# Six of the seven w_in blocks by casting transfers issued by GpSimd, with the pre-norm weight moved from w_in to x

## What was changed

Only the first block (ZQ) still goes through staging buffers and casts. The other six are written to `win` directly, as bf16, by two casting transfers each (`w(nb)`, 1 MB read per transfer), which POOL issues between its computations: ZK and SV as soon as the second of the four ZQ chunks has landed, the others later. TensorE waits for a whole block instead of for its chunks. The multiplication by the pre-norm weight goes to x: VectorE multiplies both halves of the first four transposed tiles while it takes them out of PSUM (ScalarE's half is gone), and POOL multiplies the later ones in place of its cast. SyncE's later loads wait for the landing of SU and of RG.

```diff
@@ sp_program
-            for c in range(4):
-                w_chunk(ZK, c)
-            for c in range(4):
-                w_chunk(SV, c)
             e.dma_start(out=gln[:], in_=gvec_d[:, 1024:1536]).then_inc(d_c["ld_gln"], 16)
-            for c in range(4):
-                w_chunk(SU, c)
-            for c in range(4):
-                w_chunk(ZV, c)
-                rope_load(4 + c)
+            e.wait_ge(d_w[SU], 32)
             plain("wsT", wsT_d.rearrange("p g n -> p (g n)"))
...
-            for c in range(4):
-                w_chunk(RG, c)
-            for c in range(4):
-                w_chunk(SG, c)
+            for c in range(4):
+                rope_load(4 + c)
+            e.wait_ge(d_w[RG], 32)
+            xT_load(4)
             for k in range(4, 8):
                 plain(("wout", k), w_out_v[:, k, :])
-            xT_load(4)
@@ pe_program, z
-                    if pos == 0 and k % 2 == 0:
+                    if pos == 0 and nb == ZQ and k % 2 == 0:
                         e.wait_ge(wd, W_AT[nb, k // 2])
                         e.wait_ge(wa, W_AT[nb, k // 2])
+                    if pos == 0 and nb != ZQ and k == 0:
+                        e.wait_ge(d_w[nb], 32)
@@ act_program (the casts of the other blocks go as well)
-                e.activation(out=win[:, k, nb * 512:(nb + 1) * 512], in_=stg[i][:, 512:1024], func=AF.Identity, scale=gT[:, k:k + 1]).then_inc(wa, 1)
+                e.activation(out=win[:, k, nb * 512:(nb + 1) * 512], in_=stg[i][:, 512:1024], func=AF.Copy).then_inc(wa, 1)
...
-            def xta(pos):
...
-                e.activation(out=A[sl(pos)][:, 4:8, :], in_=gx[:, 4:8, :], func=AF.Copy).then_inc(act_s["xta"], 1)
@@ dve_program (the casts of the other blocks go as well)
-            def xtd(pos):
+            def xtd(pos, n):
...
-                e.tensor_copy(out=A[sl(pos)][:, 0:4, :], in_=gx[:, 0:4, :]).then_inc(dve_s["xtd"], 1)
+                if pos == 0 and n == 0:
+                    e.wait_ge(d_c["ld_gT"], 16)
+                e.wait_ge(pe_s["xt"], 2 * pos + n + 1)
+                e.tensor_tensor(out=A[sl(pos)][:, 4 * n:4 * n + 4, :], in0=gx[:, 4 * n:4 * n + 4, :],
+                                in1=gT[:, 4 * n:4 * n + 4].unsqueeze(2).to_broadcast([128, 4, 128]), op=ALU.mult).then_inc(dve_s["xtd"], 1)
@@ pool_program
+            def w(nb):
+                for i in range(2):
+                    src = w_in.rearrange("(k p) n -> p k n", p=128)[:, 4 * i:4 * i + 4, nb * 512:(nb + 1) * 512]
+                    e.dma_start(out=win[:, 4 * i:4 * i + 4, nb * 512:(nb + 1) * 512], in_=src).then_inc(d_w[nb], 16)
...
-                e.tensor_copy(out=flat(A[sl(pos)][:]), in_=xst[:]).then_inc(pool_s["xt"], 1)
+                e.tensor_tensor(out=A[sl(pos)][:], in0=xst[:].rearrange("p (k n) -> p k n", k=8), in1=gT[:].unsqueeze(2).to_broadcast([128, 8, 128]),
+                                op=ALU.mult).then_inc(pool_s["xt"], 1)
...
             chain(0)
+            e.wait_ge(d_stg[SLOT_OF["w", ZQ, 1]], 16)
+            w(ZK)
+            w(SV)
...
             chain(3)
+            w(SU)
...
+            kr(0)
+            kr(1)
+            w(ZV)
+            kr(2)
+            kr(3)
+            w(RG)
             lnr(0)
             lnr(1)
+            w(SG)
```

More of the change, by code:

```diff
@@ L84 @@
 NSTG = 7
-STG_NAMES = ([("w", nb, c) for nb in W_BLOCKS[:5] for c in range(4)] + ["wsT"]
-             + [("w", nb, c) for nb in W_BLOCKS[5:] for c in range(4)])
+STG_NAMES = [("w", ZQ, c) for c in range(4)] + ["wsT"]
 PLAIN_NAMES = [("wout", k) for k in range(4, 8)] + [("wple", k) for k in range(2)] + ["wsTs"]
-SLOT_OF = {n: i % NSTG for i, n in enumerate(STG_NAMES)}
-SLOT_OF.update({n: (1 + i) % 4 for i, n in enumerate(PLAIN_NAMES)})
+SLOT_OF = {("w", ZQ, c): c for c in range(4)}
+SLOT_OF["wsT"] = 5
+SLOT_OF.update({n: i % 4 for i, n in enumerate(PLAIN_NAMES)})
 SLOT_LIST = [[n for n in STG_NAMES + PLAIN_NAMES if SLOT_OF[n] == i] for i in range(NSTG)]
 SLOT_USE = {n: j + 1 for names in SLOT_LIST for j, n in enumerate(names)}
[L92 to L95, removed]
+W_AT = {(ZQ, c): c + 1 for c in range(4)}
+PLAIN_AT = {n: 5 + (i // 2) for i, n in enumerate(PLAIN_NAMES[:6])}
 def prompt_tiles(pos):
@@ L186, in build_program @@
         pe_s = sems("pe", "xt z_su z_sv z_sg z_q z_k z_v z_rg qkt sc u o sgu mxt out x1t gate ple si so su7 tout tple tx1 tgate")
-        act_s = sems("act", "sq xta wa vb sv su sg g2 qk sbf mx dump x1 th so lsq tsq tx1a tth")
+        act_s = sems("act", "sq wa vb sv su sg g2 qk sbf mx dump x1 th so lsq tsq tx1a tth")
         dve_s = sems("dve", "ident xtd wd rotq rotk st6 mv svn vx sc S gst gmv ot mixa d x1 x1b th y vm km s1 sgb wsT wsTs td tx1 tx1b tg ty")
@@ L194, in build_program @@
         d_st = [st.enter_context(nc.semaphore("d_st%d" % i)) for i in range(5)]
+        d_w = {nb: st.enter_context(nc.semaphore("d_w%d" % nb)) for nb in W_BLOCKS[1:]}
         d_wo = [st.enter_context(nc.semaphore("d_wo%d" % i)) for i in range(2)]
@@ L362, in xT_load @@
             def xT_load(pos):
[L363 to L366, removed]
+                if pos > 4:
                     e.wait_ge(pool_s["xt"], pos - 4)
@@ L506, in xtr @@
                     if pos >= 2:
-                        e.wait_ge(dve_s["xtd"] if n == 0 else act_s["xta"], pos - 1)
+                        e.wait_ge(dve_s["xtd"], 2 * pos + n - 3)
                     for k in range(4 * n, 4 * n + 4):
@@ L514, in z @@
                     if pos < 4:
-                        e.wait_ge(dve_s["xtd"], pos + 1)
-                        e.wait_ge(act_s["xta"], pos + 1)
+                        e.wait_ge(dve_s["xtd"], 2 * pos + 2)
                     else:
@@ L623, in ple @@
                         if pos == 0 and n == 0:
-                            e.wait_ge(wd if k == 0 else wa, 31)
+                            e.wait_ge(wd if k == 0 else wa, 7)
                         m = e.matmul(out=gb(pg(pos) + n), lhsT=PT[sl(pos)][:, k, :], rhs=wple[:, k, n * 512:(n + 1) * 512], start=(k == 0), stop=(k == 1))
@@ L919, in w_cast @@
                 i, k = SLOT_OF["w", nb, c], 2 * c + 1
-                if nb == ZQ and c == 0:
-                    e.wait_ge(d_c["ld_gT"], 16)
                 e.wait_ge(d_stg[i], 16 * SLOT_USE["w", nb, c])
-                e.activation(out=win[:, k, nb * 512:(nb + 1) * 512], in_=stg[i][:, 512:1024], func=AF.Identity, scale=gT[:, k:k + 1]).then_inc(wa, 1)
+                e.activation(out=win[:, k, nb * 512:(nb + 1) * 512], in_=stg[i][:, 512:1024], func=AF.Copy).then_inc(wa, 1)
             def plain(name, dst, scale):
@@ L937, in sq @@
                 e.activation(out=flat(QK[sl(pos)][:]), in_=X[sl(pos)][:], func=AF.Square, accum_out=ssq(pos)).then_inc(act_s["sq"], 1)
-            def xta(pos):
-                g0 = 2 * (pos % 2)
-                gx = GG[:, g0 * 512:(g0 + 2) * 512].rearrange("p (k n) -> p k n", k=8)
-                e.wait_ge(pe_s["xt"], 2 * pos + 2)
-                e.activation(out=A[sl(pos)][:, 4:8, :], in_=gx[:, 4:8, :], func=AF.Copy).then_inc(act_s["xta"], 1)
             def vb(pos):
@@ L1016, in act_program @@
             sq(0)
-            xta(0)
             for c in range(4):
@@ L1021, in act_program @@
                 sq(p)
[L1022 to L1027, removed]
             sv(0)
@@ L1030, in act_program @@
             sv(1)
-            w_cast(SU, 1)
             qk(1)
-            w_cast(SU, 2)
-            w_cast(SU, 3)
             sv(2)
@@ L1037, in act_program @@
             sv(3)
-            w_cast(ZV, 0)
-            w_cast(ZV, 1)
-            w_cast(ZV, 2)
             qk(3)
@@ L1043, in act_program @@
             su(1)
-            w_cast(ZV, 3)
             su(2)
             su(3)
-            w_cast(RG, 0)
             vb(0)
-            w_cast(RG, 1)
             vb(1)
-            w_cast(RG, 2)
             sbf(0)
-            w_cast(RG, 3)
             vb(2)
-            w_cast(SG, 0)
             sbf(1)
             vb(3)
-            w_cast(SG, 1)
             sbf(2)
-            w_cast(SG, 2)
             g2(0)
-            w_cast(SG, 3)
             g2(1)
@@ L1150, in w_cast @@
                 i, k = SLOT_OF["w", nb, c], 2 * c
-                if nb == ZQ and c == 0:
-                    e.wait_ge(d_c["ld_gT"], 16)
                 e.wait_ge(d_stg[i], 16 * SLOT_USE["w", nb, c])
-                e.tensor_scalar(out=win[:, k, nb * 512:(nb + 1) * 512], in0=stg[i][:, 0:512], scalar1=gT[:, k:k + 1], scalar2=None, op0=ALU.mult).then_inc(wd, 1)
+                e.tensor_copy(out=win[:, k, nb * 512:(nb + 1) * 512], in_=stg[i][:, 0:512]).then_inc(wd, 1)
             def plain(name, dst, half=False):
@@ L1166, in plain @@
                     e.tensor_copy(out=dst, in_=stg[i]).then_inc(wd, 1)
-            def xtd(pos):
+            def xtd(pos, n):
                 g0 = 2 * (pos % 2)
                 gx = GG[:, g0 * 512:(g0 + 2) * 512].rearrange("p (k n) -> p k n", k=8)
-                e.wait_ge(pe_s["xt"], 2 * pos + 1)
```

(52 more changed lines are left out.)

## The computation

```python
def hybrid_layer(x, p, s0, pos, w_in, w_out, norm_pre, norm_post, ...):
    h = rms_norm(x, norm_pre)          # x * rstd * norm_pre
    z = h @ w_in                       # 1024 -> 3584 = seven blocks of 512 columns
    su = gelu(z[..., :512]); sv = gelu(z[..., 512:1024]); sg = z[..., 1024:1536]
    rq, rk, rv, rg = the other four blocks
    a_out, v_rows = spatial_gating(su, sv, sgu_w, sgu_b, sgu_ln)
    a_out = silu(sg) * a_out
    q = rotary(rq, pos); k = rotary(rk, pos) * (RET_DK ** -0.5)
    o, s_final = retention(q, k, rv, s0)
    b_out = silu(rg) * group_norm(o) * ret_gn
    mix = concatenate([a_out, b_out]) @ w_out
    x = x + rms_norm(mix, norm_post)
    x = x + sigmoid(x @ w_ple_gate) * (p @ w_ple_proj)
    return x, s_final, v_rows
```

## Where the time went without the edit

| what | value |
|---|---|
| time, median of 3 | 447.9 us (447.42 to 447.98) |
| the profiled execution | 446.41 us, span 444.9 us on its slowest core |
| busy over the span | PE 400.7 us (90%), DVE 297.9 (67%), ACT 230.2 (52%), POOL 227.9 (51%) |
| PE busy in the first 10 us, 10 to 20, 20 to 90 | 2.02, 6.95, 59.67 us |
| DMA share, 10 to 90 us | 0.96 to 1.05 in every 10 us |
| one `w_in` cast on DVE, as in the chain | 0.39 us |
| one transfer issued by POOL (L1628) | 803 ns mean |
| x of the second, third and fourth tile | first PE transposes of these at 16.30, 18.72, 21.72 us |

### One profiled run, no edit

How to read it: one execution, slowest core, us unless ns; L and a number is a source line. 1 busy time by engine, 2 the same in 40 slices (tenths; PEclk the granted TensorE clock), 3 DMA queues, 4 the chain that set the end, 5 groups by cost and what they waited for, 6 DMA issues and landing times.

```text
span 444.9 us, 8394 instructions; the slowest of 8 cores (442.2 to 444.9 us)
## 1 busy us (share of the span) xinstructions
PE 400.7 (90%) x2437; PEld 202.5 (46%) x2484; DVE 297.9 (67%) x607; ACT 230.2 (52%) x306; POOL 227.9 (51%) x319
## 2 busy tenths in 40 slices
PE   2789897789969899999899999999999999999975
PEld 1434353444424454545454544545454545454432
DVE  1397868658725585766867685949585757676755
ACT  3546675635244463736355554646473737374432
POOL 1294266734425769682627364554546373635520
PEclk9999999999979999999999999999999999999999
DMA  7999999973381384944354453637242311110202
GB/s 204 314 320 309 293 298 255 224 157 83 108 247 62 94 143 46 214 71 115 138 163 146 142 168 118 190 99 210 96 142 74 106 58 51 49 47 0 73 0 97
DMA packets 49276, 63.69 MB, mean 143 GB/s; under 512 B 11472, under 2 KB 32976, under 8 KB 49232
## 3 DMA queue, kind: packets, MB, share of 16 engines
q1 hardware_dynamic: 39152, 57.91, 41.6%
q0 software_dynamic: 10080, 5.24, 9.7%
HBM read 54.75 MB, written 13.63 MB: 154 GB/s over the span
## 4 chain that ended last, share of the span: by engine, by line
PE 61%; issue 9%; POOL 8%; DVE 8%; DMA 7%; ACT 4%; SPq 1%; DVEq 0%; POOLq 0%; ACTq 0%
PE ps_z L527 29%; PE ps_g L600 12%; PE ps_g L616 7%; DMA s_x<-x 4%; DMA s_xst<-w_in 3%; PE ps_g L625 2%; POOL s_stat L1614 1%; POOL s_su L1601 1%; POOL s_kr L1606 1%; PE ps_t L606 1%; POOL s_stage L1628 1%; PE ps_g L661 1%; PE ps_z L876 1%; DVE s_tmp L1279 1%; DVE s_stat L1259 1%
## 5 line engine op out<-in xcount | busy, mean ns | idle before, releaser
L527 PE MATMUL ps_z<-s_win,s_xt 128*128 128x512 bf16 x922 | 221.9, 384 | 13.9 <-ACT s_win L923 4.4
L527 PEld LDWEIGHTS ps_z<-s_win,s_xt 128*128 128x128 bf16 x952 | 89.9, 98 | 115.2 <-issue 22.9
L600 PE MATMUL ps_g<-s_wout,s_xt 128*128 128x512 bf16 x248 | 58.9, 379 | 2.7 <-ACT s_xt L993 1.5
L616 PE MATMUL ps_g<-s_wgate,s_xt 128*128 128x512 bf16 x232 | 53.5, 379 | 0.7 <-issue 0.2
L1199 DVE TENSOR_TENSOR s_tmp<-ps_z,s_rope 128x512 f32<-128x512 f32 x34 | 23.4, 689 | 22.6 <-PE ps_z L527 22.5
L600 PEld LDWEIGHTS ps_g<-s_wout,s_xt 128*128 128x128 bf16 x256 | 24.0, 98 | 29.0 <-issue 3.4
L1595 POOL TENSOR_SCALAR s_stat<-s_stat 128x1 f32<-128x1 f32 x17 | 8.4, 496 | 54.3 <-DVE s_stat L1210 54.3
L1009 ACT ACTIVATE s_ba<-ps_g 128x1024 f32<-128x1024 f32 x16 | 16.4, 1024 | 34.4 <-PE ps_g L616 33.2
L616 PEld LDWEIGHTS ps_g<-s_wgate,s_xt 128*128 128x128 bf16 x240 | 22.5, 97 | 25.1 <-issue 0.2
L993 ACT ACTIVATE s_xt<-ps_t 128x1024 bf16<-128x1024 bf16 x17 | 17.4, 1023 | 31.4 <-PE ps_t L588 31.4
L1239 DVE TENSOR_TENSOR s_sc<-ps_g,s_dd 128x512 bf16<-128x512 f32 x16 | 11.0, 690 | 32.5 <-PE ps_g L547 32.5
(11 more groups left out here) (146 smaller groups left out, 691.0 us busy)
## 6 DMA issues: line engine op xcount, KB each, us to landing
s_x<-x SPq DMA_DIRECT2D x17, 512.0 KB, 6.6
s_stage<-w_in SPq DMA_DIRECT2D x17, 512.0 KB, 12.2
yp<-s_x SPq DMA_DIRECT2D x15, 512.0 KB, 3.0
s_xst<-xT SPq DMA_DIRECT2D x13, 512.0 KB, 6.8
s_ba<-w_in SPq DMA_DIRECT2D x7, 512.0 KB, 11.0
s_stage<-st SPq DMA_DIRECT2D x10, 256.0 KB, 4.9
ss_out<-s_stage SPq DMA_DIRECT2D x10, 256.0 KB, 2.9
s_rope<-rope SPq DMA_DIRECT2D x17, 128.0 KB, 9.0
```

The costliest lines, as they stand in the source:

```text
L527: m = e.matmul(out=zb(pos, nb), lhsT=A[sl(pos)][:, k, :], rhs=win[:, k, nb * 512:(nb + 1) * 512], start=(k == 0), stop=(k == 7))
L600: m = e.matmul(out=gb(og(pos) + n), lhsT=A[sl(pos)][:, k, :], rhs=wout[:, k, n * 512:(n + 1) * 512], start=(k == 0), stop=(k == 7))
L616: m = e.matmul(out=gb(gg(pos) + n), lhsT=A[sl(pos)][:, k, :], rhs=wgate[:, k, n * 512:(n + 1) * 512], start=(k == 0), stop=(k == 7))
```

## Timing with the edit

Run time went up by 1.1%.

The changed kernel took 452.72 us (median of 4, 451.01 to 453.25), the kernel before 447.66 us (median of 4, 447.13 to 447.98). The ratio is 1.0108, 95% interval 1.0079 to 1.0137: slower by 1.1%, where 446.3 us was forecast. The profiled execution of the changed kernel took 453.25 us, its slowest core 451.1 us.

What follows compares the result with a forecast made beforehand. The prediction took the first 90 us as bound by full DMA engines while PE idles 21 us. From 447.9 us it took 5 gained, 3.2 lost and 0.2 for POOL's multiply: 446.3 us, range 442.0 to 451.0.

Steps and rivals of the forecast that it cites:

- Only the order of the weights and what follows a landing change: First 90 us, DMA engines full: bytes read stay the same, so weights can't arrive much sooner; PE idles 21 us there.
- The slower outcome that the forecast named: x of tiles 2 to 4 held back 8 us, POOL's longer multiply showing every other tile: about 451 us; slower 0.32.
- Casting transfers give no more bandwidth: Weight loads in the first 90 us: casting transfers read 311 GB/s, against 310 GB/s for the other queue.
- x of the fourth tile lands 5 us later, ZK is then there already, 2.5 us lost: Early loads: ZK and SV (4 MB) compete with x at half bandwidth; PE loses about 2.5 us of 5 us.
- The other 0.7 us of loss: Start of the kernel: VectorE's double extraction delays the first product by 0.7 us, part of 3.2 us lost.
- 5 us back from the casts: First 90 us: removed casts on DVE and ACT return some 2 us of PE's cast waits plus 3 us of idling.
- its 3 us: Between 20 and 90 us: PE idles about 8 us behind DVE, ACT and POOL work; 3 us expected back.
- POOL's longer multiply is absorbed: Later tiles: multiply about 2 x 1.28 us instead of 1.08, nearly all absorbed by POOL's idling; 0.2 us taken.

## Review

### Why the prediction was wrong

**Main cause of the outcome.** The changed kernel took 452.7 us, the kernel before 447.7. The change put POOL's wait for a small load of constants (144 KB), and the product made of them, ahead of the addition of q for the first tile. In the changed kernel this load lands at 26.9 us, 16.8 us after its issue; before it was 11.6 us under way. POOL idled 12.3 us for it. The buffers that VectorE's rotation writes to come free with POOL's additions of q, so the rotation waited 8.2 us, TensorE stopped twice (4.7 us), and its granted clock fell from 1.00 to 0.50, all on the slowest core; the other seven cores show stops of 4.7 to 6.4 us and a lower clock as well. With nothing but this load issued ahead of the first block, the changed kernel took 445.6 us; against the kernel before it went from a ratio of 1.0108 to 0.9929. With nothing but the order on POOL put back it took 447.1 us, a ratio of 0.9973. The order alone, put into the kernel before, cost nothing measurable (448.3 us, 0.9998): there the constants landed at 22.0 us, and TensorE waited for casts until 29.6 us anyway. So the cause is the new order together with the late landing. Why the load lands late is not tested by itself: between 12 and 27 us the casting queue takes 47% of the 16 DMA engines' time, where the load's own queue had them alone before, and no run left out ZK's transfers, which are first in it.

**The size, added up on the slowest core.** The first tile's product with the block SV ends at 47.1 us in the changed kernel and at 37.8 in the kernel before, 9.4 us later. The block ahead of it, ZK, begins 0.5 us later (29.7 for 29.2). The stops are 2.0 + 2.7 = 4.7 us. The slower clock adds 3.08 - 1.89 = 1.2 us on the 8 matmuls between the stops (8 at full clock take 1.89 us). On the 24 behind them it adds, at the full clock's 32 matmuls in 7.07 us that the kernel with the constants early shows, 7.80 - 24 x 7.07 / 32 = 2.5 us. That makes 8.9 of the 9.4 us. At the first product with the per-layer embedding weights this core is 5.6 us late (118.1 for 112.5 us), so 3.8 us were regained on the way. Between 40 and 70 us TensorE idles 0.7 us in the changed kernel and 5.3 before. The missing casts need not be the only reason, since a TensorE that is late finds other engines' work done: with the constants early, where it is not late, it idles 3.2 us. What the fall of the clock was worth by itself is read from these rows; no run here kept the stops and the clock apart.

**"Only the order of the weights and what follows a landing change."** This is the step that failed. The forecast took POOL's share of the change to be its 12 issues and its multiply. It did not look at what POOL executes between them, though the diff moved a wait and a product ahead of the q of the first tile, and it took no row on when the constants land (11.6 us under way before) or who needs POOL in the first 40 us. A queue that had slack before its q additions was made to stop; nothing in the sum stood for that. The slower outcome that the forecast named, 451 us, was near in time, but its mechanism was x held back and a dearer multiply. Neither was the cause: x of the fourth tile was as late in the kernel with the constants early (transposes at 24.5 us, 24.3 in the changed kernel), and without the multiply the time stayed at 453.1 us. That the outcome named was near is luck.

**"Casting transfers give no more bandwidth."** Right. With the constants early, the software queue wrote 154 GB/s of bf16 on average over 27 to 40 us, thus read 308 GB/s; the kernel before read 308 GB/s in the same stretch. The GB/s of the views count the bytes written (a transfer that reads 1 MB stands there with 512 KB), so a casting stretch looks half as fast as it is. With both queues at work, between 12 and 27 us, the changed kernel read 2.76 + 2 x 1.04 = 4.84 MB, and the kernel before 4.76 MB with one. The Trainium skill, page "DMA: Bandwidth & Descriptors", section "Issuing engines are not separate DMA queues", says that transfers of all issuing engines run on the same 16 engines and interleave. By that rule a second queue adds no bandwidth; the trace agrees, 4.84 MB for 4.76.

**"x of the fourth tile lands 5 us later, ZK is then there already, 2.5 us lost."** The direction was right, the size half: TensorE's transposes of it start at 24.3 us in the changed kernel and 21.7 before, 2.6 us later. ZK was not there already: TensorE waited 0.5 us for it, and 1.2 us with the constants early. ZK begins at 29.7 and 30.2 us instead of 29.2, so this term cost 0.5 to 1.0 us and not 2.5. The other 0.7 us of loss, for VectorE's double extraction of the first tile, did not show: the first product begins 0.6 us later (10.5 for 9.9 us), but TensorE has to wait for the casts of ZQ in both kernels and ends the first tile's ZQ at 16.5 us in both.

**"5 us back from the casts."** Hidden by the stops, and neither its size nor its mechanism is fully shown. With the constants early the changed kernel is 0.7% (0.5 to 0.9%) faster than the kernel before, 3.2 us. That is the gain less the 0.5 to 1.0 us by which ZK begins late, so about 4 us were gained by the rest of the change; this is an estimate from these two numbers. Where they come from is less clear. The 2.1 us of waiting for casts behind ZQ are gone, but TensorE waits 1.7 us for blocks of `w_in` to land instead. The waits for ScalarE's copies of q and k (1.2 us) and its gelu (0.9 us) are gone too, as the forecast hoped of its 3 us. No run took the casts away by themselves. The forecast's net, 447.9 - 446.3 = 1.6 us, had the right sign for that kernel and was too small.

**"POOL's longer multiply is absorbed."** Right. It takes 1.93 us in place of 1.08 (the forecast said 2.6), POOL's idle time ahead of the statistics falls from 32.4 to 24.1 us in sum, and with it turned back into a cast the changed kernel took 453.1 us, no less than 452.7.

### What to carry to other kernels

When transfers are given to an engine that also computes, list what that engine executes around them in order, and for each wait in that list ask when its data lands now and who waits for what stands behind it. A small load that is wanted early belongs ahead of bulk loads. If it waits its turn in one queue while another queue runs, it can land later (16.8 us under way here instead of 11.6); moving 144 KB was worth 7 us. And ask what hides a stop: 11 us of idle POOL were free in the kernel before, as long as TensorE had to wait for the weights anyway.

### What the runs showed of the hardware

- A load of 144 KB issued at about 10 us, after 4.7 MB had been issued on the same queue, took 11.6 us to land with that queue alone (11.2 to 12.5 us on the eight cores). With casting transfers that read 4 MB issued on the second queue it took 16.8 us (15.6 to 17.5), and with 2 MB 17.5 us (15.3 to 17.6). So what stood further back in the second queue took nothing from it. The Trainium skill, page "DMA: Bandwidth & Descriptors", section "Queues, rings and completion order", says that each DMA engine takes packets in turn from the queues that have work; by that rule the depth of the second queue doesn't matter, and the trace agrees.
- POOL issued casting transfers of 512 KB (written) at 0.77 us each in the median, four in a row in 3.24 us, without a stop. So their cost on POOL is small but not free: 1.5 us more of it ahead of q went with a ratio of 1.0167 where the changed kernel had 1.0108.
- TensorE's granted clock on the slowest core of the changed kernel fell to 0.50 (1.2 GHz) at about 34 us, half a microsecond after the end of a stop of 2.0 us, stayed there through the next stop of 2.7 us and was back at 1.00 after some 5 us of unbroken work. In the changed kernel with the order on POOL put back, stops of 1.57 and 1.54 us left it at 1.00. In the kernel before with the new order on POOL it was 0.50 from about 29.2 to 32.6 us on one core that stopped for 2.72 us until 29.6 us. The kernel before has falls too: over 30 to 50 us its mean granted clock is 0.91 and 0.92 on two cores and 1.00 on six, where the changed kernel has 0.74 to 0.91 on all eight.
- VectorE's extraction of 128x512 from PSUM took 0.69 us both as a cast and as a product with a broadcast operand.
